# Other kept gate weights, and the per-layer gate fetched ahead of the last down chunks

## The edit

Experts 3 and 4 use the kept first gate chunks in place of experts 30 and 31; the places and the moment of their loads stay the same. The loops over experts are unrolled for experts 1 to 4. SyncE issues the four chunks of the per-layer gate after the last expert's gate and up chunks and ahead of its two down chunks. ScalarE makes the high parts ahead of the last expert's scaling step (y), and VectorE makes all low parts, whole chunks, ahead of adding the experts' sums; GpSimd makes none. In the branch for experts with more than 64 rows the order is as before.

```diff
@@ -117,12 +117,11 @@
 
             return ring_parts[:, (c + PLE_CHUNKS) if part == 0 else c, :]
 
-        def gate_low(eng, ops, c, tiles, done):
-
-            eng.wait_ge(s["pg_high"], c + 1)
-            cols = slice(tiles[0] * D, (tiles[-1] + 1) * D)
-            ops.tensor_tensor(gate_part(c, 1)[:, cols], ring_low[:, c, cols], gate_part(c, 0)[:, cols],
-                              ALU.subtract).then_inc(s[done], 1)
+        def gate_low(dve, c):
+
+            dve.wait_ge(s["pg_high"], c + 1)
+            nc.vector.tensor_tensor(gate_part(c, 1), ring_low[:, c, :], gate_part(c, 0),
+                                    ALU.subtract).then_inc(s["pg_low"], 1)
 
         w_o_sb = view(wide, 0, 8192, "p (k n) -> p k n", k=KD)
         x_parts = wide[:, 0:3072].bitcast(BF16).rearrange("p (t s d) -> p t s d", t=NT, s=3)
@@ -179,8 +178,9 @@
 
 
 
-        kept_gate = {E - 2: [(0, 2, reg_d[:, 0:2048]), (2, 1, reg_f[:, 512:1536]), (3, 1, wide[:, 7168:8192])],
-                     E - 1: [(0, 4, reg_e[:, 0:4096])]}
+        KEPT = (3, 4)
+        kept_gate = {KEPT[0]: [(0, 2, reg_d[:, 0:2048]), (2, 1, reg_f[:, 512:1536]), (3, 1, wide[:, 7168:8192])],
+                     KEPT[1]: [(0, 4, reg_e[:, 0:4096])]}
         kept_chunks = {e: sum(tiles for _, tiles, _ in pieces) // GROUP for e, pieces in kept_gate.items()}
 
         def missed(i, c):
@@ -272,8 +272,8 @@
 
 
 
-        def load_chunks(sp, i, e, first_chunk=0):
-            for c in range(first_chunk, RING):
+        def load_chunks(sp, i, e, first_chunk=0, end_chunk=RING):
+            for c in range(first_chunk, end_chunk):
                 if not isinstance(i, int) or i > 0:
                     sp.wait_ge(s["chunk_used"], (i - 1) * RING + (c + 1))
                 rows = mats[c // PER_MAT][0, e, (c % PER_MAT) * ROWS:(c % PER_MAT + 1) * ROWS, :]
@@ -424,26 +424,31 @@
             ops.tensor_tensor(x_parts[:, 1, 2, half], rows_ffn[1][:, half], x_parts[:, 1, 1, half],
                               ALU.subtract).then_inc(s["parts_ready"], 1)
 
-        def over_passes(eng, first, body, last, pairs=E // 2 - 1):
+        def over_passes(eng, first, body, last):
 
             first()
-            with eng.Fori(0, pairs) as pair:
-                body(pair * 2 + 1, pair * 2 + 1, 1)
-                body(pair * 2 + 2, pair * 2 + 2, 0)
+            for e in range(1, KEPT[1] + 1):
+                body(e, e, e % 2)
+            with eng.Fori(0, (E - 2 - KEPT[1]) // 2) as pair:
+                body(pair * 2 + (KEPT[1] + 1), pair * 2 + (KEPT[1] + 1), 1)
+                body(pair * 2 + (KEPT[1] + 2), pair * 2 + (KEPT[1] + 2), 0)
             last()
 
-        def overflow(eng, body, end=None):
+        def overflow(eng, body, end=None, begin=None, otherwise=None):
 
             eng.wait_ge(s["flag_ready"], 1)
             n = eng.value_load(flag[0:1, 0:1], min_val=0, max_val=T)
             with eng.If(n > SLOTS):
+                if begin:
+                    begin()
                 with eng.Fori(0, E) as e:
                     for chunk in range(1, CHUNKS):
                         body(e * (CHUNKS - 1) + (E + chunk - 1), e, chunk)
                 if end:
                     end()
             with eng.Else():
-                pass
+                if otherwise:
+                    otherwise()
 
         block = ctx.enter_context(nc.Block())
@@ -512,8 +517,8 @@
 
             sp.wait_ge(s["wo_tiles"], 1)
             sp.dma_start(w_proj_sb, w_ple_proj[0].rearrange("(k p) n -> p k n", p=P)).then_inc(proj_dma, 16)
-            places_free = {E - 2: [("bias_ready", 1), ("scores_done", 8), ("wo_done", NT)],
-                           E - 1: [("wo_done", NT)]}
+            places_free = {KEPT[0]: [("bias_ready", 1), ("scores_done", 8), ("wo_done", NT)],
+                           KEPT[1]: [("wo_done", NT)]}
             for e, pieces in kept_gate.items():
                 for (first_tile, tiles, place), (done, count) in zip(pieces, places_free[e]):
                     sp.wait_ge(s[done], count)
@@ -521,18 +526,33 @@
                     rows = w_gate[0, e, c * ROWS:(c + 1) * ROWS, :].rearrange("(p k) n -> p k n", p=P)
                     sp.dma_start(place.rearrange("p (k n) -> p k n", n=D), rows[:, r:r + tiles, :]
                                  ).then_inc(kept_dma, 16)
-            with sp.Fori(1, E - 2) as i:
+            for i in range(1, KEPT[1] + 1):
+                load_chunks(sp, i, i, kept_chunks.get(i, 0))
+            with sp.Fori(KEPT[1] + 1, E - 1) as i:
                 load_chunks(sp, i, i)
-            for i in kept_gate:
-                load_chunks(sp, i, i, kept_chunks[i])
-            overflow(sp, lambda i, e, chunk: load_chunks(sp, i, e),
-                     lambda: sp.wait_ge(s["chunk_used"], E * CHUNKS * RING))
+            load_chunks(sp, E - 1, E - 1, 0, 2 * PER_MAT)
             rows = D // PLE_CHUNKS
-            for c in range(PLE_CHUNKS):
-                sp.wait_ge(s["chunk_used"], (E - 1) * RING + c // 2 + 1)
-                sp.dma_start(ring_low[:, c, :],
-                             w_ple_gate[0, c * rows:(c + 1) * rows, :].rearrange("(p k) n -> p (k n)", p=P)
-                             ).then_inc(pgate_dma[c], 16)
+
+            def load_gate():
+                for c in range(PLE_CHUNKS):
+                    sp.wait_ge(s["chunk_used"], (E - 1) * RING + c // 2 + 1)
+                    sp.dma_start(ring_low[:, c, :],
+                                 w_ple_gate[0, c * rows:(c + 1) * rows, :].rearrange("(p k) n -> p (k n)", p=P)
+                                 ).then_inc(pgate_dma[c], 16)
+
+            def last_down():
+                load_chunks(sp, E - 1, E - 1, 2 * PER_MAT)
+
+            def gate_and_down():
+                load_gate()
+                last_down()
+
+            def used_and_gate():
+                sp.wait_ge(s["chunk_used"], E * CHUNKS * RING)
+                load_gate()
+
+            overflow(sp, lambda i, e, chunk: load_chunks(sp, i, e), end=used_and_gate, begin=last_down,
+                     otherwise=gate_and_down)
             sp.dma_start(g_final, norm_final.rearrange("(a d) -> a d", a=1).partition_broadcast(P)
                          ).then_inc(final_dma, 16)
             sp.wait_ge(s["out_ready"], 2)
@@ -597,8 +617,6 @@
                                     ALU.subtract).then_inc(s["part_step"], 1)
             third_half(pool, nc.gpsimd, 0)
 
-            for c in range(PLE_CHUNKS):
-                gate_low(pool, nc.gpsimd, c, (0,) if c else (0, 1), "pg_low_p")
             power_rows(2)
             power_rows(3)
@@ -866,8 +884,9 @@
                 pe_down(pe, 0, 2)
                 start_sums()
 
-            def one(i, e, b, kept=(), before=0):
-                pe_expand(pe, i, b, 0, kept, before)
+            def one(i, e, b):
+                pe_expand(pe, i, b, 0, kept_gate[i] if isinstance(i, int) and i in kept_gate else (),
+                          i if isinstance(i, int) else E)
                 pe_expand(pe, i, b, 1)
                 pe_combine(pe, i - 1, 1 - b)
                 gather(i + 1, e + 1, 1 - b)
@@ -876,7 +895,7 @@
 
             def last_one():
                 i, b = E - 1, 1
-                pe_expand(pe, i, b, 0, kept_gate[i], i)
+                pe_expand(pe, i, b, 0, before=E)
                 pe_expand(pe, i, b, 1)
                 pe_combine_tile(pe, i - 1, 0, 0)
                 pe_turn(pe, i)
@@ -886,12 +905,7 @@
                 pe_combine_tile(pe, i, b, 0).then_inc(s["tile_combined"], 1)
                 pe_combine_tile(pe, i, b, 1).then_inc(s["combined"], 1)
 
-            def last_three():
-                one(E - 3, E - 3, 1)
-                one(E - 2, E - 2, 0, kept_gate[E - 2], E - 2)
-                last_one()
-
-            over_passes(pe, first_pass, one, last_three, pairs=E // 2 - 2)
+            over_passes(pe, first_pass, one, last_one)
 
             def further(i, e, chunk):
                 gather(i, e, 0)
@@ -923,9 +937,7 @@
             for k in range(KD):
                 if k == 4:
                     turn_tail(1)
-                pe.wait_ge(s["pg_low_p"], k // 2 + 1)
-                if k >= 2:
-                    pe.wait_ge(s["pg_low_v"], k // 2)
+                pe.wait_ge(s["pg_low"], k // 2 + 1)
                 if k % 4 == 0:
                     pe.wait_ge(s["x_low"], 1 + k // 4)
                 for piece in pieces[:2]:
@@ -1072,7 +1084,6 @@
             def last_one():
                 act_sigmoid(act, E - 1)
                 act_hT(act, E - 1)
-                act_y(act, E - 1, 1)
 
             over_passes(act, first_pass, one, last_one)
@@ -1082,12 +1093,21 @@
                 act_hT(act, i)
                 act_y(act, i, 0)
 
-            overflow(act, further)
-
-
             def gate_high(c):
                 act.wait_ge(pgate_dma[c], 16)
+                if not c:
+                    act.wait_ge(s["chunk_used"], (E - 1) * RING + 2 * PER_MAT)
```

(20 more changed lines are left out.)

## The program it belongs to

```python
h = h + merged @ w_o[i]
h = h + moe_ffn(rmsnorm(h, norm_ffn[i]), w_router[i], b_router[i], w_gate[i], b_gate[i],
                w_up[i], b_up[i], w_down[i], b_down[i])
pg = jax.nn.sigmoid(rmsnorm(h, norm_ple[i]) @ w_ple_gate[i])
h = h + pg * (p[i] @ w_ple_proj[i])
...
return rmsnorm(h, norm_final)
# moe_ffn, for the rows xb of expert e:
g = jnp.minimum(xb @ w_gate[e] + b_gate[e], SWIGLU_LIMIT)
u = jnp.clip(xb @ w_up[e] + b_up[e], -SWIGLU_LIMIT, SWIGLU_LIMIT)
y = ((u + 1.0) * (g * jax.nn.sigmoid(SWIGLU_ALPHA * g))) @ w_down[e] + b_down[e]
```

## The kernel as it stood

| | |
|---|---|
| time, median of 3 runs (lowest to highest) | 1208.47 us (1207.62 to 1209.38) |
| the profiled execution, its own time | 1208.55 us |
| its span in the profile | 1206.0 us |
| PE busy | 1107.6 us (92%) |
| DVE, ACT, POOL busy | 268.1, 150.1, 27.4 us |
| read from HBM | 438.17 MB |
| chain that ended last: DMA, PE | 52%, 44% |

### Profiler output for the unedited kernel

The page is one execution under the profiler, slowest core; times in us unless marked ns, Lnnn a source line. Parts: engine busy times, 40 slices in busy tenths (PEclk is TensorE's granted clock), DMA queues, the critical chain, the costliest instruction groups (busy, mean ns, idle before and its releaser), DMA issues.

```text
span 1206.0 us, 15419 instructions
## 1 busy us (share of the span) xinstructions
PE 1107.6 (92%) x6470; PEld 519.9 (43%) x6470; DVE 268.1 (22%) x571; ACT 150.1 (12%) x326; POOL 27.4 (2%) x40
## 2 busy tenths in 40 slices
PE   8999999999999988888888888888888888888997
PEld 6887787543333333333333333333333333333336
DVE  1854235531111111111111111111111111111136
ACT  2012230210101000000000001000000000000033
POOL 2000000100000000000000000000000000000022
PEclk8999999999999999999999999999999999999999
DMA  9853535469999999999999999999999999999960
GB/s 301 301 173 105 210 121 198 174 260 425 424 432 427 428 430 429 428 427 431 427 428 430 429 428 427 432 427 428 430 429 428 427 432 427 428 429 428 426 283 35
DMA packets 52669, 439.60 MB, mean 364 GB/s; under 512 B 5003, under 2 KB 23971, under 8 KB 27556
## 3 DMA queue, kind: packets, MB, share of 16 engines
q1 hardware_dynamic: 52356, 438.19, 87.4%
q10 hardware_dynamic: 288, 1.05, 0.2%
HBM read 438.17 MB, written 1.05 MB: 364 GB/s over the span
## 4 chain that ended last, share of the span: by engine, by line
DMA 52%; PE 44%; DVE 2%; issue 1%; ACT 1%; SPq 0%; POOL 0%; POOLq 0%; DVEq 0%
DMA ring_low<-in_w_up 51%; PE bank L321 16%; PE bank L651 11%; PE bank L342 5%; PE bank L749 2%; PE bank L769 2%; PE bank L288 1%; PE bank L352 1%; PE bank L679 1%; PE bank L680 1%; PE bank L916 1%; DMA reg_c<-in_conv_w 1%; PE bank L795 0%; PE bank L329 0%; ACT wide L410 0%
## 5 line engine op out<-in xcount | busy, mean ns | idle before, releaser
L321 PE MATMUL bank<-ring_low,wide 128*64 128x512 f32 x2016 | 455.3, 596 | 57.4 <-DMA ring_low<-in_w_up 54.3
L321 PEld LDWEIGHTS bank<-ring_low,wide 128*64 128x64 f32 x2016 | 137.8, 136 | 355.9 <-issue 235.9
L342 PE MATMUL bank<-ring_high,wide 128*64 128x512 f32 x1024 | 226.8, 595 | 21.3 <-ACT wide L410 21.3
L342 PEld LDWEIGHTS bank<-ring_high,wide 128*64 128x64 f32 x1024 | 70.7, 137 | 155.9 <-issue 127.9
L387 DVE TENSOR_SCALAR wide<-bank 128x512 f32<-128x512 f32 x32 | 22.1, 692 | 460.5 <-PE bank L321 460.5
L651 PE MATMUL bank<-hnT,ring_low 128*128 128x256 f32 x512 | 115.3, 386 | 0.8 <-DVE hnT L1155 0.8
L651 PEld LDWEIGHTS bank<-hnT,ring_low 128*128 128x128 f32 x512 | 98.1, 193 | 16.0 <-issue 1.3
L391 DVE TENSOR_SCALAR wide<-bank 128x512 f32<-128x512 f32 x32 | 22.1, 692 | 225.3 <-PE bank L321 225.3
L288 PEld LDWEIGHTS bank<-sel,wide 128*128 128x128 bf16 x1536 | 54.1, 118 | 24.8 <-issue 24.3
L352 PE MATMUL bank<-wide 64*128 64x512 f32 x256 | 63.9, 616 | 0.0
L288 PE MATMUL bank<-sel,wide 128*128 128x64 bf16 x1536 | 57.4, 199 | 0.0
(11 more groups left out here) (215 smaller groups left out, 567.4 us busy)
## 6 DMA issues: line engine op xcount, KB each, us to landing
ring_high<-in_w_down SPq DMA_DIRECT2D x64, 2048.0 KB, 21.8
ring_low<-in_w_up SPq DMA_DIRECT2D x64, 2048.0 KB, 25.6
ring_low<-in_w_gate SPq DMA_DIRECT2D x62, 2048.0 KB, 24.4
ring_low<-in_w_in SPq DMA_DIRECT2D x18, 1024.0 KB, 8.8
wide<-in_w_o SPq DMA_DIRECT2D x2, 2048.0 KB, 13.0
ring_low<-in_w_ple_gate SPq DMA_DIRECT2D x4, 1024.0 KB, 17.2
ring_low<-in_w_attn_out SPq DMA_DIRECT2D x1, 2048.0 KB, 7.5
ring_low<-in_w_conv_out SPq DMA_DIRECT2D x1, 2048.0 KB, 9.1
```

Of the source, the lines that this page charges most:

```text
L321: last = nc.tensor.matmul(dst[n * 64:(n + 1) * 64, :], xT[:, GROUP * c + kk, :], at[:, col + n * HALF:col + (n + 1) * HALF], start=False, ...
L342: last = nc.tensor.matmul(bank_y[n * 64:(n + 1) * 64, :], hT[:, k % 4, (k // 4) * 64:(k // 4 + 1) * 64], ring_slot(slot)[:, kk * D + n * H ...
```

## Expected

Transfers were taken to bound the kernel from about 310 us until the weights end, near 1166 us. A later down product, 4.7 us, plus 0.7 for half clock, minus 1.8 given back, made +3.6 us: 1212.0 us, range 1208.5 to 1216.0.

## Timing with the edit

About level: a run takes 0.5% more time than it did.

The changed kernel took 1214.74 us (median of 6 runs, 1214.27 to 1215.5), the kernel before 1208.49 us beside it: a ratio of 1.005, 95% interval 1.0037 to 1.0064, so 6.2 us slower. The profiled execution took 1214.27 us and its span is 1212.5 us (1206.0 us before).

What follows compares the result with a forecast made beforehand.

Steps and rivals of the forecast that it cites:

- The direction: Whole kernel: slower, by 3.6 us; chances 0.68 slower, 0.19 within 0.2%, 0.13 faster by over 0.2%.
- Its strongest argument for a faster kernel: Tail: shrinks by 6 us instead of 1.8, last chunk 1 us sooner, about 1206 us; faster by over 0.2%: chance 0.13.
- The step that failed: Transfer stream: ends at the same moment, about 1166 us, since early use of the kept weights buys nothing when it is full.
- the sum of +3.6 us: End of the kernel: 4.7 us later down product plus 0.7 us half clock minus 1.8 us given back.
- The second down chunk: Last expert: lands near 1165.3 us, 3.5 us of product still follow, so it ends near 1169 us, 4.7 us later.
- The wait of 7 us: Ahead of the last down chunks: TensorE stands idle for some 7 us while the gate passes.
- The give-back of 1.8 us: Tail: TensorE's 1.64 us wait for a low part goes, and perhaps 0.2 us of contention.
- The part that was forecast: Gate product: the splits are done before the down product ends, so TensorE's 1.64 us wait for a low part goes.
- the 0.2 us of contention: Given back at the end of the kernel: perhaps 0.2 us of contention, besides the 1.64 us wait.
- The clock: Last down product: after the idle gap TensorE may come back at half clock, for which 0.7 us is added.

## Review

### Why the prediction was right, and where it missed

**The main cause.** The per-layer gate, 4 MB, was put ahead of the last two down chunks in a stream of transfers that runs full from about 360 us to its end. So the last down product, which nothing after it can do without, moved to the very end of the stream: it ended at 1172.7 us in place of 1164.3 us, after a wait of 7.95 us. With the gate's loads cut to an eighth and all else kept (so that the gate product was computed from incomplete weights), the wait ahead of the product was gone, the product ended at 1164.5 us and the kernel took 1206.59 us in place of 1216.68 us. With the order alone changed, and the kept chunks used for experts 30 and 31 as before, the kernel was slower by 0.24% (0.13 to 0.36%), 2.9 us: about half of the 6.2 us. The other half came with using the kept chunks for experts 3 and 4, which made the stream itself longer, by some 3 us.

**The direction and, for the order, the mechanism were right.** The prediction said that the bytes stay the same, that the last down chunks take the gate's place at the end, that TensorE waits for them, and that finished splits give back less than that costs. It forecast 1212.0 us, +3.6 us, in a range of 1208.5 to 1216.0 us; it became 1214.74 us, +6.2 us. That the range held is in part luck: 3 us of the measured cost stood in no term. Its strongest argument for a faster kernel, a tail shorter by 6 us, didn't come true: the most that any run got was 3.7 us.

**The step that failed** is "I expect the transfer stream to end at the same moment", with its reason, that using the kept weights early only lets the transfers run further ahead and buys nothing. It buys nothing, but it costs: the stream ended later. At experts 3 and 4 TensorE is the slower side (29.31 of 30 us busy) and the loads queue only as fast as it frees places in the ring; in the kernel before a down chunk issued there landed 12.0 us after (median of 300 to 330 us), which is little over the 4.9 us of each of two chunks. With the kept chunks used here the median was 10.4 us, and 9.7 us from 330 to 360 us where it had been 15.8 us; the stream fell to 411 and 401 GB/s, 3.2 us of transfers lost. That this is so because the chunks which need not be loaded leave just this short queue with too little in it is the reading that fits; it isn't shown step by step. The DMA engines' busy share hardly fell (1.00 and 0.98, against 1.01), and with the early use alone the loss was larger, 4.7 us, at a median of 11.4 us. With the kept chunks used for experts 5 and 6 the stream stayed at 427 and 428 GB/s and the kernel was only 0.21% slower than before (0.08 to 0.35%), against 0.50% (0.37 to 0.64%) and 0.55% (0.35 to 0.76%) for the changed kernel in two measurements. Counted from the issue of two down chunks near 300 us, the last down product started after 866.1 to 866.7 us in three profiles with the dips and after 862.8 to 863.6 us in three without, all with the gate ahead of the down chunks, though two of these three have the loops over experts unrolled further. So the cause of the longer stream is where the kept chunks are used, and not the unrolling.

**The two parts need each other.** With the early use alone, the gate still last, the stream lost 4.7 us from 300 to 360 us, its last transfer landed at 1172.4 us in place of 1167.6 us, and the kernel took the time of before, ratio 1.0002 (0.9989 to 1.0016). The lost time reaches the end only when the last down product hangs on the end of the stream.

**Terms mis-sized, in opposite directions.** For the order alone the sum of +3.6 us was near (2.9 us), but not by good terms. The second down chunk was put at 1165.3 us, by adding the median landing time of the gate's chunks to the last one's issue; with the order alone it landed at 1166.9 us, and the product ended at 1170.8 us and not near 1169 us. With the wait filled by matmuls on unused data the last chunk was counted as landed, by an estimate, 3.6 us after the mean DMA engine had passed it. The wait of 7 us doesn't follow from the prediction's own landing: at 4.9 us for each chunk the first would land at 1160.4 us, some 3 us after TensorE is free at 1157.3 us. That 7.95 us were measured in the changed kernel is chance as far as that term goes; with the order alone it was 5.53 us. The give-back of 1.8 us was too small by as much: from the end of the down product to the end of the span it was 41.7 us before and 38.1 us with the order alone. The part that was forecast came out: the gate product's first 24 matmuls took 5.8 us in place of 7.7. The rest is the clock, which no term had: from the start of the transposes to the start of the gate product it was 4.7 us before, at 0.57 of the full clock from 1170 to 1174 us, and 3.0 us with the order alone, at full clock. In the changed kernel it was 4.5 us, and 39.8 us from the end of the product: there the clock was at 1.2 GHz again from 1178 us on, and the eight transposes and ten filler matmuls took 1.98 and 3.05 us, against 1.23 and 2.32 us with the order alone. The idle ahead of them was 2.61 us, but 2.29 us in its second profile, with the same low clock, and 2.36 us with the order alone, without it; so the length of this idle doesn't part them. No run shows the 0.2 us of contention that the sum gave back.

**The clock** was priced at 0.7 us for the down product. With the wait filled by matmuls on unused data, the product took 8.4 us in place of 9.06 us: 0.6 us, as near as that can be read. It ended no sooner for that, 875.1 us after the issue of the down chunks near 300 us in both, since it then waited 1.12 us for its second chunk.

What stays open: how the early use lowers the stream's rate, whether the tail's half clock in the changed kernel comes with it, and why TensorE stood 2 us longer than elsewhere ahead of the tail's transposes with the early use alone, and stopped for 1.83 us amid them with the kept chunks used for experts 9 and 10.

### What to carry to other kernels

When transfers bound a kernel, ask of each place in the stream what work still has to follow it: last should come what has the shortest work behind it, and moving bytes that can wait ahead of bytes that can't costs up to what the bytes take; here 4 MB, 9.8 us of the stream, cost 2.9 us, since the down product had had its chunks early before and the tail gave some back. Where in a stream a load is saved matters too: here it cost some 3 us of transfers at experts 3 and 4, where the loads only just kept ahead, and nothing that shows in the windows when it was moved to experts 5 and 6. Whether such a loss shows at the end is decided by what hangs on the stream's last byte.

### What the runs showed that was not expected

- A transfer of 64 KB over 8 partitions is not small to its neighbours: four of them held the stream at 156 GB/s for 5 us, where four of 128 KB over 128 partitions cost nothing that shows (a wait of 1.31 us for the last up chunk, against 1.26 us in the changed kernel).
- The last chunk of the stream landed some 3.6 us after the mean DMA engine had passed it (an estimate from one profile).
- TensorE stood idle ahead of the transposes in every tail, 2.3 to 2.7 us, once 4.5 us, and once with 1.8 us more amid them. In eight of ten profiles no releaser is named, in the two with the gate's loads cut it is VectorE's adding of the sums. The changed kernel itself showed 2.61 and 2.29 us; what made the two long stops isn't shown.
- The front of one and the same kernel began 2.6 us apart in two profiles (170.7 and 173.3 us), more than some of the effects looked for.
